# Main rows first with their values and memory queries, prefix rows in three blocks, main keys and queries last

**Profiler page.** One profiled execution on the slowest core, in us unless ns is written; L12 is line 12 of the kernel. 1 busy time (PEld: TensorE's weight loads), 2 busy tenths in 40 slices (PEclk: granted clock), 3 DMA queues, 4 the chain that ended last, 5 costly groups with the idle time before them and its releaser, 6 DMA issues.

```text
span 807.9 us, 12230 instructions; the slowest of 8 cores (792.0 to 807.9 us)
## 1 busy us (share of the span) xinstructions
PE 691.6 (86%) x4417; PEld 404.6 (50%) x4417; DVE 292.0 (36%) x513; ACT 218.0 (27%) x451; POOL 221.5 (27%) x290
## 2 busy tenths in 40 slices
PE   0567769799999999999976797695989999999995
PEld 0323246456766567555544464463656554444442
DVE  0543646674100203325241231342343455342434
ACT  3051644352012212110121323212962121101012
POOL 7141253211000203644534362533222110000001
PEclk9988859999999999999997898897999999999998
DMA  9843080795440598994977368779931961352522
GB/s 208 177 161 143 4 273 37 92 189 62 88 67 1 84 169 143 163 158 128 167 150 97 40 77 118 107 118 121 167 53 38 226 109 73 110 202 105 208 105 105
DMA packets 81901, 97.77 MB, mean 121 GB/s; under 512 B 4641, under 2 KB 75826, under 8 KB 77106
## 3 DMA queue, kind: packets, MB, share of 16 engines
q0 software_dynamic: 60272, 44.11, 41.0%
q1 hardware_dynamic: 21570, 52.87, 19.7%
HBM read 125.18 MB, written 15.89 MB: 175 GB/s over the span
## 4 chain that ended last, share of the span: by engine, by line
PE 64%; DMA 15%; ACT 7%; issue 5%; DVE 5%; POOL 4%; SPq 0%; DVEq 0%; ACTq 0%; POOLq 0%
PE P L313 22%; PE P L684 15%; PE P L319 12%; DMA ss<-S0f 8%; PE P L407 3%; DMA xf<-xpre 2%; PE P L341 2%; PE T L330 2%; DMA ck<-ckT 1%; DMA cv<-cv 1%; ACT junk L710 1%; POOL Sb L1393 1%; PE P L432 1%; ACT L754 1%; PE P L667 1%
## 5 line engine op out<-in xcount | busy, mean ns | idle before, releaser
L313 PE MATMUL P<-hT,W 128*128 128x384 bf16 x1536 | 271.2, 336 | 0.8 <-DVE branchT L1137 0.7
L313 PEld LDWEIGHTS P<-hT,W 128*128 128x128 bf16 x1536 | 154.0, 101 | 103.3 <-issue 14.8
L684 PE MATMUL P<-wo,branchT 128*128 128x512 bf16 x576 | 124.6, 379 | 0.0
L319 PE MATMUL P<-W,hT 128*128 128x384 bf16 x576 | 95.1, 326 | 0.0
L684 PEld LDWEIGHTS P<-wo,branchT 128*128 128x128 bf16 x576 | 56.3, 98 | 67.5
L319 PEld LDWEIGHTS P<-W,hT 128*128 128x128 bf16 x576 | 56.1, 98 | 36.3
L754 ACT ACTIVATE branchT<-P 128x384 bf16<-128x384 f32 x48 | 23.0, 491 | 123.9 <-PE P L313 123.8
L1223 DVE TENSOR_TENSOR ysl<-P,xres 128x512 f32<-128x512 f32 x36 | 24.9, 691 | 74.8 <-PE P L684 74.8
L330 PE MATMUL T<-ident,x_tok 128*128 128x128 bf16 x128 | 13.0, 274 | 33.8 <-POOL x_tok L1278 24.4
L914 ACT ACTIVATE xres<-ysl 128x2048 f32<-128x2048 f32 x8 | 15.3, 1910 | 95.3 <-DVE ysl L1223 95.3
L1265 POOL TENSOR_SCALAR nms<-nss 128x1 f32<-128x1 f32 x19 | 3.7, 194 | 129.0 <-ACT junk L710 80.8
(11 more groups left out here) (184 smaller groups left out, 851.7 us busy)
## 6 DMA issues: line engine op xcount, KB each, us to landing
W<-w_in POOLq DMA_DIRECT2D x14, 1536.0 KB, 17.4
xf<-xpre SPq DMA_DIRECT2D x8, 1024.0 KB, 9.5
xf<-xp SPq DMA_DIRECT2D x8, 1024.0 KB, 6.2
wo<-w_out POOLq DMA_DIRECT2D x4, 2048.0 KB, 31.2
xres<-xp SPq DMA_DIRECT2D x8, 1024.0 KB, 5.0
yp<-ysl SPq DMA_DIRECT2D x8, 1024.0 KB, 4.2
S0f<-s SPq DMA_DIRECT2D x16, 288.0 KB, 6.4
ss<-S0f SPq DMA_DIRECT2D x16, 288.0 KB, 4.3
```

The costliest lines, as they stand in the source:

```text
L313: ins = pe.matmul(P[b][0:m, 0:n], lhsT=w[:, k, c0:c0 + m], rhs=act_T[:, k, t0:t0 + n], start=(k == 0), stop=(k == 15))
L319: ins = pe.matmul(P[b][:, 0:n], lhsT=act_T[:, k, t0:t0 + 128], rhs=w[:, k, c0:c0 + n], start=(k == 0), stop=(k == 15))
L684: ins = pe.matmul(P[b][:, 0:512], lhsT=branchT[:, k, t * 128:(t + 1) * 128], rhs=wo[q][:, k, :], start=(k == 0), stop=(k == 15))
```

**Starting point.**

| what | before |
|---|---|
| median of the runs | 807.98 us |
| the profiled execution, and its span | 809.01 us, 807.9 us (cores 792.0 to 807.9) |
| TensorE busy, mean granted clock of the slowest core | 691.6 us (86%), 0.94 |
| VectorE, ScalarE, GpSimd busy | 292.0, 218.0, 221.5 us |
| chain that ended last, by engine | PE 64%, DMA 15%, ACT 7%, issue 5%, DVE 5%, POOL 4% |

**Computes.**

```python
h = rmsnorm(x, norm_w)
a_u, a_v, a_g, b_q, b_k, b_v, b_r, b_g, x_q, x_g = split(h @ w_in)   # widths 768 768 768 384 384 768 16 768 512 512
a_o = u * (tril(W_s) @ rmsnorm(a_v) + b)                 # chunks of 128 rows
log_a = log_sigmoid(b_r @ b_wa + b_ba) / 16              # decay per key channel and row
o_b, s = gla(b_q, b_k, b_v, log_a, s0)                   # S_t = diag(exp(log_a_t)) S_{t-1} + k_t v_t; o_t = q_t S_t
mk, mv = split(rmsnorm(mem) @ w_mem_kv)                  # 256 memory rows
o_x = softmax(x_q mk / sqrt(128)) mv
y = x + concat(a_o*silu(a_g), rmsnorm(o_b)*silu(b_g), o_x*silu(x_g)) @ w_out
```

**Change tried.** The main rows come first. Tiles are loaded in the order main, prefix (from the block nearest the end of the prefix to its beginning), memory. TensorE begins with the values of the main rows and their memory queries (three of four column groups), then takes the prefix in blocks of 384, 384 and 256 rows with the blocks' key transposes between the steps, and forms `M`. The decays of the main rows begin beside `M`; S follows, then keys and queries of the main rows alternate with the rest of the decays, which live in a ring of three tiles `g` instead of a whole array `G`. The slab `v0` is loaded a second time (`v0b`) for S. The weights of `b_r` come from an array that the host has laid out with one row per partition (`wr`). Memory rows pass through the same three buffers `xf` as the others.

```diff
-PB = [(0, 512), (512, 512)]
+PB = [(0, 384), (0, 384), (0, 256)]
+PTILES = [5, 6, 7, 2, 3, 4, 0, 1]
+SLABS = {"v0": ("in", C_BV, 384, 2, None), "v1": ("in", C_BV + 384, 384, 1, None), "x0": ("in", C_XQ, 384, 3, None),
+         "k": ("in", C_BK, 384, 2, ("v_mm", 0, 8)), "v0b": ("in", C_BV, 384, 3, ("xq_mm", 2, 2)), "q": ("in", C_BQ, 384, 3, ("S_mm",)),
+         "x1": ("in", C_XQ + 384, 384, 1, ("S_mm",)), "kv0": ("kv", 0, 384, 2, ("k_mm", "m", 2, 2)),
+         "kv1": ("kv", 384, 384, 3, ("q_mm", 2, 2)), "kv2": ("kv", 768, 256, 0, ("qin", 2, 2)),
...
+MAIN = [(c, b) for b in range(3) for c in range(3)]
...
-    TILES = [(dr["xpre"], t) for t in range(8)] + [(dr["xp"], t) for t in range(8)] + [(dr["xs"], 0)]
+    TILES = [(dr["xp"], t) for t in range(8)] + [(dr["xs"], 0)] + [(dr["xpre"], t) for t in PTILES] + [(dr["mem"], t) for t in range(2)]
...
+            rows_tr(0)
+            wv0 = slab("v0")
+            values(0, 0, wv0)
+            for i in (1, 2):
                 rows_tr(i)
+                values(0, i, wv0)
+            wv1 = slab("v1")
+            for i in range(3):
+                values(1, i, wv1)
+            for i in range(3, 9):
+                rows_tr(i)
+                values(0, i, wv0)
+                values(1, i, wv1)
+                if i == 5:
+                    wx = slab("x0")
+                    for c in range(3):
+                        xqueries(c, 0, wx)
+            rows_tr(9)
+            xqueries(0, 1, wx)
...
+            wk = slab("k")
             decay("p", 0)
             z("p", 0)
             for c in range(3):
                 keys("p", 0, c, wk)
+            for c in range(3):
+                rows_tr(12 + c)
+                xqueries(c, 2, wx)
             decay("p", 1)
+            prefix_rows(0)
             z("p", 1)
             for c in range(3):
                 keys("p", 1, c, wk)
+            rows_tr(15)
+            rows_tr(16)
+            decay("p", 2)
+            prefix_rows(1)
+            z("p", 2)
+            for c in range(3):
+                keys("p", 2, c, wk)
+            decay("m", 0)
+            prefix_rows(2)
+
+            pe.wait_ge(S["kob_p"], at("kob_p", 2, 2))
             for k in range(16):
...
+                if k == 3:
+                    z("m", 0)
+                if k == 9:
+                    decay("m", 1)
+            for i in (17, 18):
+                rows_tr(i)
+            decay("m", 2)
+
+            wv = [slab("v0b"), wv1]
...
+            for j, (c, b) in enumerate(MAIN):
+                keys("m", b, c, wk)
+                if j == 1:
+                    z("m", 1)
+                if j == 3:
+                    wq = slab("q")
+                if j >= 3:
+                    queries(MAIN[j - 3][1], MAIN[j - 3][0], wq)
+                if j == 4:
+                    z("m", 2)
+            for c, b in MAIN[6:]:
+                queries(b, c, wq)
+            w = slab("x1")
+            for b in range(3):
+                xqueries(3, b, w)
```

GpSimd's list at the start:

```diff
+            load("v0")
...
+            rows(0)
+            rows(1)
+            load("v1")
+            rows(2)
+            pool.dma_start(out=rw[:], in_=dr["wr"]).then_inc(S["w_r"], up("w_r", by=16))
+            rows(3)
+            load("x0")
+            rows(4)
```

More of the change, by code:

```diff
@@ L167, in program @@
         area(BR0)
[L168 to L171, removed]
+        x_tok = sb("x_tok", [128, 8, D], BF16)
+        junk = sb("junk", [128, D], BF16)
+        assert place["at"] <= W0
+        area(BR0 + 6 * 2 * NT)
         hmT = sb("hmT", [128, 16, 256], BF16)
+        area(W0)
         kob_p = sb("kob_p", [128, 8, 384], BF16)
-        area(W0 + 12288)
-        x_tok = sb("x_tok", [128, 8, D], BF16)
+        ex = {n: [sb(f"{n}{i}", [128, 384], F32) for i in range(2)] for n in ("exg", "ce")}
+        assert place["at"] <= W0 + 12288
+        area(W0)
         ws_f = sb("ws_f", [128, 4, 128], F32)
         wss_f = sb("wss_f", [128, 4, 128], F32)
+        area(W0)
+        exq = [sb(f"exq{i}", [128, 384], F32) for i in range(4)]
         area(K0)
         xf = [sb(f"xf{i}", [128, D], F32) for i in range(3)]
[L183 to L194, removed]
+        kout_p = sb("kout_p", [128, 3, 384], BF16)
+        area(K0 + 8192)
+        mxsb = [sb(f"mxsb{i}", [128, D], BF16) for i in range(2)]
         area(K0)
@@ L200, in program @@
         L1 = place["at"]
+        area(L1)
+        xsb = [sb(f"xsb{i}", [128, D], BF16) for i in range(2)]
+        area(L1)
+        preT = sb("preT", [128, 16, 384], BF16)
+        g = [sb(f"g{i}", [128, 384], F32) for i in range(3)]
+        area(L1)
+        M = sb("M", [128, 16, 384], BF16)
+        G0 = K0 + 45568
         area(G0)
@@ L208, in program @@
         Psn = sb("Psn", [128, 256], BF16)
[L210 to L217, removed]
+        area(L3)
+        rT = [sb(f"rT{i}", [17, 384], F32) for i in range(2)]
         area(L1)
@@ L358, in keys, with queries, values, xqueries @@
                 held[bk] = ("kout", g, b, c)
+            def queries(b, c, w):
+                t0, n = TB[b]
+                bq = take(("q", b, c))
+                feat(bq, 128, hT, t0, n, w, c * 128, "q_mm", b, c)
+                held[bq] = ("qin", b, c)
+            def values(half, t, w):
+                pe.wait_ge(S["hT"], at("hT", t, 1))
+                b = take(("v", half, t))
+                tok(b, hT, tile_of(t), w, 0, 384, "v_mm", half, t)
+                held[b] = ("vb", half, t)
+            def xqueries(c, b, w):
+                pe.wait_ge(S["hT"], at("hT", 3 * b + 2, 1))
+                t0, n = TB[b]
+                bq = take(("xq", c, b))
+                feat(bq, 128, hT, t0, n, w, (c % 3) * 128, "xq_mm", c, b)
+                held[bq] = ("qx", c, b)
+            def prefix_rows(b):
+                m = PB[b][1] // 128
+                for c in range(3):
+                    tb = (3 * b + c) % 2
+                    free(f"T{tb}")
+                    pe.wait_ge(S["kout"], at("kout", "p", b, c))
+                    for t in range(m):
+                        ins = pe.transpose(out=T[tb][:, t * 128:(t + 1) * 128], in_=kout_p[:, c, t * 128:(t + 1) * 128], identity=ident[:])
+                    ins.then_inc(S["kp_tr"], up("kp_tr", b, c))
+                    held[f"T{tb}"] = ("kob_p", b, c)
             def gate(name, c, b):
@@ L373, in pe_program @@
             pe.wait_ge(S["cst"], at("cst", "ident"))
-            for i in range(4):
-                rows_tr(i)
+            banks(0, 1, 2, 3, 4, 5)
+            rows_tr(0)
+            wv0 = slab("v0")
+            values(0, 0, wv0)
+            for i in (1, 2):
+                rows_tr(i)
+                values(0, i, wv0)
[12 more added lines that the diff above has]
+            xqueries(0, 1, wx)
+            rows_tr(10)
+            xqueries(1, 1, wx)
+            rows_tr(11)
+            xqueries(2, 1, wx)
+            pe.wait_ge(S["cdma"], last("cdma"))
             pe.wait_ge(S["w_r"], at("w_r"))
-            pe.wait_ge(S["cdma"], last("cdma"))
-            banks(0, 1, 2)
+            wk = slab("k")
             decay("p", 0)
             z("p", 0)
-            wk = slab("k")
-            banks(3, 4, 5)
             for c in range(3):
                 keys("p", 0, c, wk)
-                rows_tr(4 + c)
-            rows_tr(7)
-            banks(0, 1, 2)
+            for c in range(3):
+                rows_tr(12 + c)
+                xqueries(c, 2, wx)
             decay("p", 1)
+            prefix_rows(0)
             z("p", 1)
@@ L712, in act_program @@
[L712 to L732, removed]
-                    act.activation(out=gtl[i % 2][:, 0:n], in_=gte[i % 2][:, 0:n], func=AF.Ln, bias=1.0).then_inc(S["gtl"], up("gtl", g, b, c))
+                act.wait_ge(S[f"x{i % 3}"], at(f"x{i % 3}", i))
@@ new lines, in square, with r_copy @@
+                if i:
+                    act.wait_ge(S["ss"], at("ss", i - 1))
+                act.activation(out=junk[:], in_=xf[i % 3][:], func=AF.Square, accum_out=nss[:, i:i + 1]).then_inc(S["ss"], up("ss", i))
+            zs = [(x, b, c) for x in "pm" for b in range(3) for c in range(3)]
+            def r_copy(x, b):
+                n = (PB if x == "p" else TB)[b][1]
+                i = b + (3 if x == "m" else 0)
+                act.wait_ge(S["r_mm"], at("r_mm", x, b))
+                if i < 2:
+                    act.wait_ge(S["cst"], at("cst", "rT", i))
+                else:
+                    act.wait_ge(S["z_mm"], at("z_mm", "pm"[(i - 2) // 3], (i - 2) % 3, 2))
+                act.copy(out=rT[i % 2][0:16, 0:n], in_=P[bank_of["r", x, b]][0:16, 0:n]).then_inc(S["rT"], up("rT", x, b))
@@ new lines, in decays @@
+            def decays(j):
+                c, b = MAIN[j]
+                G = g[j % 3]
+                act.wait_ge(S["G"], at("G", "m", b, c))
+                if j >= 2:
+                    act.wait_ge(S["kout"], at("kout", "m", *MAIN[j - 2][::-1]))
+                else:
+                    act.wait_ge(S["kout"], at("kout", "p", 2, 2))
```

(248 more changed lines are left out.)

255 lines of the change are left out of this document (92 added, 163 removed).

**Outcome.** Change in run time: +5.0%.

The changed kernel takes 848.97 us (median of 4 runs, 845.19 to 851.76) against 808.35 us for the kernel before beside it: ratio 1.0501, 95% interval 1.045 to 1.0552, 40.6 us more. One of the four runs of the kernel before took 848.37 us, 5% above its fastest; runs over 1.5% above the fastest of the same kernel are left out of every ratio here. The prediction said 789 us, with 774 to 806.

A forecast was written before the change was run, and what follows sets the result against it. TensorE's list was taken to set the time over the first 317 us. Lost time 88 us before, less 71 after, plus 2 from the clock, gave 19 us saved: 789 us, range 774 to 806.

The forecast's parts named there:

- the start: Before the first matmuls, near 30 us: the first slab still takes about 21.5 us, so 30 us stay lost.
- the 71: First 317 us of the changed kernel: all TensorE time expected to be lost after the change, 71 us instead of 88.
- the prefix's rows, decays and keys: Chains of the second and third prefix block: 12 us expected to be lost there.
- the ring and the main decays: Main decays, kept in a ring of tiles: 8 us of TensorE time expected to be lost.
- the query slab: Query weights, which may load only after S with about 11 us of keys ahead: 5 us expected to be lost.
- That 88 us were lost in the first 165 us, to be filled: Kernel before, up to 164.78 us: TensorE has about 77 us of work, so 88 us are lost.
- the estimate of 77 us of work: TensorE's work before 164.78 us: key blocks and two decays 28, M 21, rows 15, main decays 8, rest 5.
- That 27 main blocks would fill the thin part: Up to 165 us: 18 value and 9 memory query blocks, 73 us, go where TensorE was thin.
- 8 for v1 and the rows behind it: Main values after the start: 8 us expected lost waiting for the second value slab and the rows after it.
- kv1 and kv2, put at 8 us: Memory keys and values: their second and third weight slabs, now loaded just in time, were expected to lose 8 us.
- The clock should fall less often: 2 more: TensorE's granted clock in the first 317 us: fewer falls, worth 2 us more saved.
- The strongest way to the other side: Slabs take 26 us with 12 us of cover: q 14, kv1 with kv2 14, ring stalls 16; 812 us; slower 0.13.

**Why the prediction was wrong.**

The main cause of the 40.6 us: the new order puts the inputs of TensorE's list right ahead of their use. Behind the start, up to the end of the memory values, TensorE waits 29.6 us for weight slabs (12.8 for k, the slab of the keys, and 16.8 for kv0 and kv1, those of the memory rows), where it waited for none before, and 17.9 us for the row tile that it has just transposed. Idle time in this stretch grew from 59.4 to 95.4 us. Runs show it: with the tiles transposed one ahead of their value blocks the kernel took 834.0 us in place of 849.0; with the prefix keys taken from a slab that was already there, so that the slab k was not waited for at its place, 839.7; with both 820.5, which is 28.4 us of the 40.6. For the other 12 us no run singles out a cause.

The forecast was off by 59 us: 19 less were forecast, and the two spans differ by 40 the other way. The old order had 59.4 us of idle time to fill and not 88, which is 29 us. The new order has 95.4 and not 71, 24 us. TensorE's busy time rose by 10.8 where 2 were to be saved, 13 us. Behind the stretch 6.7 came back. TensorE's waits set beside the terms of the 71: the start 32.7 for 30, the rows 17.9 for 8, the prefix's rows, decays and keys 7.5 for 12, the ring and the main decays 5.9 for 8, the query slab none for 5, kv0 and kv1 16.8 for 8, and with no term k 12.8 and the memory rows 1.6.

- **That 88 us were lost in the first 165 us, to be filled** was the sum's start, and about 30 of them were no idle time. TensorE was idle 57.4 us up to 165 us (it was busy 107.6), and 25.6 of them lie before 31.5 us, in a start that the new order has as well. The other 31 us were busy time that the estimate of 77 us of work didn't hold: the mean granted clock from 31.5 to 164.8 us was 0.85, which at 133 us can be worth at most 0.15 x 133 = 20 us (an estimate), and the rest is work that was put too low. Filling gaps does not give the clock's part back unless the new order keeps TensorE fed, and it did not: the mean granted clock of the stretch went from 0.93 to 0.90.
- **That 27 main blocks would fill the thin part** was right as an order, and wrong in that these blocks have inputs of their own. The first term behind the start, "8 for v1 and the rows behind it", was mis-sized: a tile's transpose, VectorE's two copies (0.40 and 1.23 us in the chain, 0.74 apart) and its value blocks stand in line, eight waits of up to 2.3 us, 17.9 us in all.
- **The slab k had no term.** The prediction doesn't name it. It may leave only after the last use of its slot by the first half of the values, and the list puts that at 126 us, four blocks before the first prefix decay. It took 25 us to land and TensorE waited 12.8; with the tiles transposed ahead the wait was 19.5. This term, put at nothing without a reason, and that of the rows are the steps that failed inside the 71.
- **kv1 and kv2, put at 8 us**, cost a wait of 16.8 us with kv0 on the slowest core (7.2 to 14.5 on the other seven). The mechanism was named, the size was half. But its price in the end is small: with k not waited for and tiles ahead, taking these waits out as well moved the time from 820.5 to 816.4 us only, and the intervals of the two ratios overlap (1.0074 to 1.015 and 1.0042 to 1.0112). The states of the samples, which come by DMA too, were waited for instead: 14.1 us, 4.6 before the change, and the state steps took 101.5 us on the slowest core, 89.8 before. In the changed kernel, where state steps begin late, they last 82 us (369.0 to 451.0), and behind the memory values 6.7 us come back. That the states and the slabs hold each other up is likely by this; no run shows it by itself.
- **The ring of decays (8 us) and the query slab (5 us)** were put too high for the slowest core: 5.9 us for the main decays, 3.4 of them for the keys of the ring, and none for the query slab. Two other cores waited 4.4 us for the query slab, and the slowest one 4.1 with the tiles transposed ahead.
- **"The clock should fall less often: 2 more"** had the wrong sign. TensorE was busy 268.9 us for this stretch. The same list of 1728 matmuls took 253.4 us, at a granted clock of 0.95 in place of 0.90, in the run with tiles ahead and without the waits for k, kv1 and kv2. So 15.5 us of busy time went with the waits. The window of the kv1 wait and the one behind it, changed kernel (us; busy us of PE, PEld, DVE, ACT, POOL with counts; granted clock, DMA share, GB/s):

```profile
336.00:353.00 17.00, 0.97 (x9) 0.62 (x7) 0.49 (x2) 0.37 (x1) 1.14 (x1) 0.64 1.21 181
353.00:366.00 13.00, 11.72 (x89) 9.37 (x87) 2.91 (x7) 2.24 (x6) 2.38 (x3) 0.81 1.13 152
```

The clock falls during the wait, and the first key block behind it takes 3.57 us where three such blocks before it took 5.40, 1.8 each. The Trainium skill, "TensorE: Matmul & The Clock Gate", section "HAM oscillation — how this bites in real kernels", describes this: a wait for a DMA lets the array fall back to its lower clock, and the work behind it begins cold. This trace agrees.

The gain that was forecast isn't there even without these waits: with them gone the kernel was still 0.8% slower than before (816.4 us, ratio 1.0077, interval 1.0042 to 1.0112), not 19 us faster. The stretch up to the memory values was then 4 us shorter on the profiled core (313.3 against 317.4 us) and the state steps nearly 12 us longer. The strongest way to the other side named in the prediction, slabs of 26 us with 12 us of cover, was the right mechanism at kv1, but at the wrong place otherwise: it named the query slab, and it was k. What a new order without x0's and v0's late landings would be worth was not tried; with tiles ahead x0 left at 47.2 us and landed 34.5 us later, and TensorE was waiting for it then. Nor was an earlier place for the loads of x0 and k in GpSimd's list, where rows to be scaled stand ahead of them.

**What to carry to other kernels.**

When work is moved into a gap, list for each moved block when its inputs can leave (which use frees the slab's slot, which row is transposed just before it) and how many microseconds of other work stand between; a slab that takes 25 to 30 us to land needs that much, at every place, or the gap moves along. Transposes whose result passes through another engine belong one tile ahead in the list. And count what the DMA engines must bring behind the stretch: a wait that is taken away can come back there, as it did here with 14.1 us for the states of the samples. The Trainium skill, "DMA: Bandwidth & Descriptors", section "Rules for kernel authors", says to issue a DMA early and wait for it late; the kernel before did so with kv0 and kv1, 34 us ahead, and waited for neither.

**What the runs showed of the hardware.**

The time of a slab is not a fixed price: in the changed kernel the slabs, of 1536 or 1024 KB, landed 13.1 to 34.9 us after they left (median 18.7), and the longest was one of 1024 KB, kv2, which left together with kv1. In the run with the tiles ahead v0 took 33.2, x0 34.5 and k 29.2 us in the chain, each beside row tiles. There TensorE came 20 us sooner to k, k landed 13 us sooner, and TensorE waited 6.7 us longer for it (12.8 to 19.5), so that its landing, not TensorE, set the pace there.

A wait costs busy time as well: the same list of 1728 matmuls was busy 268.9 us at a mean granted clock of 0.90, and 253.4 us at 0.95 with the waits for k, kv0 and kv1 taken away and the tiles transposed ahead.
